# First stage of a hybrid decoder step in a new order: projections among the norms and gates, value products tile by tile, K and V gathered in turn, states among the last sample

**Trace summary.** One profiled execution on the slowest core, in us unless ns is written; L12 is line 12 of the kernel. 1 busy time (PEld: TensorE's weight loads), 2 busy tenths in 40 slices (PEclk: granted clock), 3 DMA queues, 4 the chain that ended last, 5 costly groups with the idle time before them and its releaser, 6 DMA issues.

```text
span 4064.4 us, 41979 instructions
## 1 busy us (share of the span) xinstructions
PE 2927.4 (72%) x12200; PEld 1434.6 (35%) x12200; DVE 2819.0 (69%) x6758; ACT 906.6 (22%) x1933; POOL 2252.2 (55%) x2286
## 2 busy tenths in 40 slices
PE   5968888898478788875877779985767666445545
PEld 3545555565434334421333335441213322001111
DVE  6576872133686677778867777777886678877773
ACT  1424111242211144431111134442111110000000
POOL 1110110100376677777766666777776667667775
PEclk8978999999789887887888886877878888777777
DMA  6565895432799998999999999999999999999998
GB/s 248 180 265 215 365 388 184 152 97 80 283 387 411 407 359 327 370 375 399 381 410 410 407 384 336 384 357 364 408 392 410 410 409 399 369 402 394 409 409 327
DMA packets 420420, 1388.40 MB, mean 342 GB/s; under 512 B 46054, under 2 KB 122534, under 8 KB 407902
## 3 DMA queue, kind: packets, MB, share of 16 engines
q0 software_dynamic: 306432, 1216.48, 76.4%
q1 hardware_dynamic: 87534, 140.06, 9.9%
q10 hardware_dynamic: 26224, 29.15, 2.1%
HBM read 1332.98 MB, written 56.86 MB: 342 GB/s over the span
## 4 chain that ended last, share of the span: by engine, by line
DMA 23%; POOL 19%; PE 14%; issue 11%; DVE 9%; PEld 3%; DVEq 1%; ACT 1%; PEldq 0%; ACTq 0%; POOLq 0%; SPq 0%
POOL st_rows L1461 19%; DMA st_rows<-in_peer_v,st_expert_v 19%; PE st_ps_y L1884 4%; DMA st_rows<-in_peer_u,st_expert 3%; DVE st_rows L2189 3%; PE st_ps_q L1800 2%; PE st_ps_m L1810 2%; PE st_ps_m L1747 2%; PE st_ps_t L1781 1%; PE st_ps_m L1816 1%; DMA st_in_sb<-scr_o_sb 1%; PEld st_ps_t L1781 0%; PEld st_ps_y L1936 0%; PE st_ps_y L1899 0%; DVE st_rest L2073 0%
## 5 line engine op out<-in xcount | busy, mean ns | idle before, releaser
L1884 PE MATMUL st_ps_y<-st_rows,st_diag 128*32 128x512 f32 x4096 | 1114.5, 663 | 629.9 <-DMA st_rows<-in_peer_v,st_expert_v 604.8
L1461 POOL DMA_INDIRECT st_rows<-in_peer_v,st_expert_v x1024 | 1054.8, 1030 | 469.6 <-issue 281.3
L1461 POOL DMA_INDIRECT st_rows<-in_peer_u,st_expert x1024 | 1061.3, 1036 | 451.1 <-issue 289.3
L2189 DVE CUSTOM_DVE_ANT_0 st_rows<-st_rows,st_ps_m 128x1024 f32<-128x1024 f32 x624 | 745.8, 1220 | 324.1 <-DMA st_rows<-in_peer_u,st_expert 293.2
L1884 PEld LDWEIGHTS st_ps_y<-st_rows,st_diag 128*32 128x32 f32 x4096 | 207.0, 116 | 1499.4 <-DMA st_rows<-in_peer_v,st_expert_v 840.1
L2189 DVE CUSTOM_DVE_ANT_0 st_rows<-st_rows,st_h 128x1024 f32<-128x1024 f32 x400 | 475.5, 1221 | 76.3 <-DMA st_rows<-in_peer_u,st_expert 70.4
L602 PE MATMUL pd_ps<-pd_w,pd_xnT 128*128 128x256 f32 x1152 | 273.9, 398 | 23.2 <-ACT pd_stage L511 12.9
L424 POOL DMA_INDIRECT pd_kv<-in_cache_v,pd_rows x32 | 34.7, 1085 | 389.8 <-DVE pd_z L863 376.4
L602 PEld LDWEIGHTS pd_ps<-pd_w,pd_xnT 128*128 128x128 f32 x1152 | 227.0, 200 | 66.7 <-issue 34.5
L1839 PE MATMUL st_ps_q<-st_shared 128*128 128x128 f32 (+3 forms) x1024 | 238.2, 392 | 6.7 <-DMA st_shared<-in_w_pq_heads 3.2
L1839 PEld LDWEIGHTS st_ps_q<-st_shared 128*128 128x128 f32 x1024 | 178.6, 196 | 58.9 <-issue 9.5
(11 more groups left out here) (334 smaller groups left out, 4001.9 us busy)
## 6 DMA issues: line engine op xcount, KB each, us to landing
st_shared<-in_w_pq_heads SPq DMA_DIRECT2D x32, 1024.0 KB, 8.1
st_rows<-in_peer_u,st_expert POOLq DMA_INDIRECT x1024, 11.4
st_rows<-in_peer_v,st_expert_v POOLq DMA_INDIRECT x1024, 11.3
pd_w<-in_w_in SPq DMA_DIRECT2D x14, 1024.0 KB, 11.3
scr_proj<-pd_stage ACTq DMA_DIRECT2D x8, 1152.0 KB, 30.3
st_rows<-scr_factors SPq DMA_DIRECT2D x20, 416.0 KB
scr_score<-st_sc_out ACTq DMA_DIRECT2D x64, 130.0 KB
st_sc<-scr_score SPq DMA_DIRECT2D x64, 130.0 KB
```

What stands on the lines that cost most here:

```text
L1461: pool.indirect_dma_start(rows[n % R][:, :], None, src, bass.IndirectOffsetOnAxis(ap=idx, axis=0)).then_inc(row_loaded[n % R], 16)
L1884: ins = nc.tensor.matmul(ps_y[j * QUAD:(j + 1) * QUAD, c * 512:(c + 1) * 512], diag[k % 2][:, QS * j + q, :], rows[n % R][:, c * 512:(c + ...
L2189: nc.vector.tensor_tensor_reduce(out=rows[n % R][:, :], in0=rows[n % R][:, :], in1=hb, scale=1.0, scalar=0.0, op0=ALU.mult, op1=ALU.add, a ...
```

**Timings so far.**

- time, median of 3 runs: 4058.74 us (4054.81 to 4083.26)
- profiled execution, its own time: 4066.18 us
- its span in the trace: 4064.4 us
- mean granted TensorE clock: 0.829 of full speed
- PE, DVE, ACT, POOL busy: 2927.4, 2819.0, 906.6, 2252.2 us
- weight loads (PEld) busy: 1434.6 us
- HBM traffic: 342 GB/s over the span

**Task.**

```python
xp = layer_norm(concat([meta, x_prompt]), g, b); xs = layer_norm(x_sample, g, b)
q_sb, k_sb, v_sb, q_hg, f_hg, i_hg, g_hg = split(xn @ w_in)          # 1024 -> 7 x 512, f32
# gates of the recurrence, per head: forget factor, key, query
log_f = logaddexp(log(lb), log1p(-lb) + log_sigmoid(f_raw)); k = (1 - lb) * sigmoid(-f_raw); q = silu(q_raw) * HG_SCALE
# each sample: one query against 4,096 cached rows (K and V behind a page table) of 8 heads x 64
z = q . K * SB_SCALE + bias;  sp = softplus(z);  after = reverse_cumsum(sp) - sp
o = exp(log_sigmoid(z) - after) @ V
# each sample: one step of the recurrent state (4 heads x 128 x 128)
S = exp(log_f) * S + outer(k, i_hg);  o_hg = q @ S
```

**Patch.**

- The order of the column groups is new. The first I_HG group is projected row block by row block as soon as each block is normalised, and a second and third group of rows (V_SB, I_HG + 256) stand among the units of the two gate pairs.
- The places of the attention steps come from tables by unit: the sums (AFTER_UNIT), the logarithms and exponentials on ScalarE, and each V tile's product by itself (VALUE_UNIT). Four places stand behind the last unit.
- K tiles of the next sample and V tiles of this one are gathered in turn, and the ring of 5 buffers stays.
- VectorE does the gates in five smaller portions for each pair instead of three, reads the output of the previous sample earlier, and updates the states among the products of samples 6 and 7 and behind them.
- Loads, stores and waits follow the new order. No arithmetic is added or removed.

```diff
-COL_ORDER = (Q_SB, Q_SB + W_COLS, F_HG, Q_HG, I_HG, F_HG + W_COLS, Q_HG + W_COLS, I_HG + W_COLS,
-             K_SB, V_SB, K_SB + W_COLS, V_SB + W_COLS, G_HG, G_HG + W_COLS)
+COL_ORDER = (Q_SB, I_HG, Q_SB + W_COLS, F_HG, Q_HG, V_SB, F_HG + W_COLS, Q_HG + W_COLS, I_HG + W_COLS,
+             K_SB, V_SB + W_COLS, K_SB + W_COLS, G_HG, G_HG + W_COLS)
+AFTER_UNIT = (29, 48, 67, 75, 88, 100, 110, 113)
+VALUE_UNIT = ((38, 38, 38, 40), (52, 52, 52, 53), (70, 70, 70, 71), (79, 80, 82, 84), (92, 92, 93, 95), (104, 104, 105, 106),
+              (111, 111, 111, 112), (113, 113, 113, 113))
+LOG_UNIT = (24, 44, 60, 71, 82, 94, 106, 110)
+EXP_UNIT = (35, 49, 69, 78, 91, 102, 109, 110)
+O_UNIT = (48, 61, 79, 92, 103, 113, 113, 113)
+SLOT_TABLE = (((3, (0,)), (4, (1, 2)), (5, (3, 4)), (6, (5, 6)), (7, (7, 8))), ((8, (0,)), (9, (1, 2)), (10, (3, 4)),
+              (11, (5, 6)), (12, (7, 8))))
+STATE_UNIT = (106, 107, 109, 109, 110, 110, 111, 112)
+STATE_SLOT = (27, 28, 28, 29, 29, 30, 31, 32)
+NEW_ROWS_UNIT = 92
...
-    units = [("sample", 0, 0, 0), ("sample", 1, 0, 0)]
+    q_parts = [i for i, c0 in enumerate(COL_ORDER) if c0 < Q_SB + SB_WIDTH]
+    early = COL_ORDER.index(I_HG)
+    units = [("sample", i, part, 0) for part, i in enumerate(q_parts)] + [("rows", early, NB - 1, 0)]
+    for r in range(3):
+        units += [("rows", early, b, 0) for b in range(3 * r, min(3 * r + 3, NB - 2))]
+        units += [("turned", q_parts[0], c, r) for c in range(2)]
+    units += [("rows", early, NB - 2, 0)]
+    units += [("turned", q_parts[1], c, r) for r in range(3) for c in range(2)]
     f_groups = [i for i, c0 in enumerate(COL_ORDER) if F_HG <= c0 < F_HG + HG_WIDTH]
     q_groups = [i + 1 for i in f_groups]
     for i, c0 in enumerate(COL_ORDER):
-        if c0 < Q_SB + SB_WIDTH:
-            units += [("turned", i, c, r) for r in range(3) for c in range(2)]
-        elif i in f_groups:
+        if i in f_groups:
             heads = [(a, r) for a in range(2) for r in range(3)]
             units += [("f", i, *heads[0]), ("f", i, *heads[1])]
+            beside = [("rows", i + 2, b, 0) for b in range(NB)]
             for j in range(2, PAIR_ITEMS):
-                units += [("f", i, *heads[j]), ("q", i + 1, *heads[j - 2])]
-            units += [("q", i + 1, *heads[-2]), ("q", i + 1, *heads[-1])]
-        elif i not in q_groups:
+                units += [("f", i, *heads[j]), ("q", i + 1, *heads[j - 2]), beside[j - 2]]
+            units += [("q", i + 1, *heads[-2]), beside[4], ("q", i + 1, *heads[-1])] + beside[5:]
+        elif i > f_groups[-1] + 2:
             units += [("rows", i, b, 0) for b in range(NB)]
-    needs = [{"sample": 0, "turned": min(3 * u[3] + 3, NB - 1)}.get(u[0], NB - 1) for u in units]
+    needs = [{"sample": 0, "turned": min(3 * u[3] + 3, NB - 1), "rows": (u[2] + 1) % NB if u[1] == early else NB - 1}.get(u[0], NB - 1) for u in units]
     item_of = lambda n: PAIR_ITEMS * (f_groups + q_groups).index(units[n][1]) % (2 * PAIR_ITEMS) + 3 * units[n][2] + units[n][3]
...
-    VALUES_AT = {f0 + 16: 0, f1 + 1: 1}
-    for s, t in enumerate((72.5, 80.8, 89, 97.2, 102), 3):
-        AFTER_AT[unit_at(t)] = s
-    for s, t in enumerate((68.2, 76, 84.3, 92.5, 100.7, 104.8), 2):
-        VALUES_AT[unit_at(t)] = s
-    STORE_O_AT = {unit_at(t): s for s, t in enumerate((47.5, 69, 77, 86, 94, 102, 107))}
-    state_at = [106 + 2 * b for b in range(NS)]
-    STATE_AT = {unit_at(t): b for b, t in enumerate(state_at)}
-    STORE_S_AT = {unit_at(t + 2.5): b for b, t in enumerate(state_at)}
-    LOAD_S_AT = {unit_at(t): b for b, t in enumerate([101 + b for b in range(4)] + [109.5 + 2 * b for b in range(4)])}
-    NEW_ROWS_AT = unit_at(99)
-    SLOTS_AT = {n + 8 * p: (p, slots) for p in range(2) for n, slots in ((3, (0, 1, 2)), (4, (3, 4, 5)), (5, (6, 7, 8)))}
...
-    tile_k = lambda s, g: GROUPS * (2 * s - 1 if s > 0 else 0) + g
-    tile_v = lambda s, g: (GROUPS * (2 * s + 2) if s < NS - 1 else GROUPS * (2 * NS - 1)) + g
+    GATHERS = [("k", 0, g) for g in range(GROUPS)]
+    for s in range(NS):
+        late = [("k", s + 1, g) for g in range(GROUPS) if s + 1 < NS]
+        GATHERS += late[0:2]
+        for g in range(GROUPS):
+            GATHERS += [("v", s, g)] + late[g + 2:g + 3]
+
+    tile_k = lambda s, g: GATHERS.index(("k", s, g))
+    tile_v = lambda s, g: GATHERS.index(("v", s, g))
...
-                    for j in range(2):
-                        sp.wait_ge(stage_stored[j], 32)
+                    for j, stored in I_STORED:
+                        sp.wait_ge(stage_stored[j], stored)
...
-            load_w(1)
+            load_w(q_parts[1])
             load_x(2)
+            load_w(early)
...
-            for n in range(len(units)):
+            for n in range(N_UNIT + LATE):
                 if n in LOAD_W_AT:
                     load_w(LOAD_W_AT[n])
-                if n in LOAD_Q_AT:
-                    load_q(LOAD_Q_AT[n])
+                for s in at(AFTER_UNIT, n):
+                    if s + 2 < NS:
+                        load_q(s + 2)
...
-                if n in STORE_O_AT:
-                    store_o(STORE_O_AT[n])
-                if n in STORE_S_AT:
-                    store_state(STORE_S_AT[n])
-                if n in LOAD_S_AT:
-                    load_state(LOAD_S_AT[n])
+                for s in at(O_UNIT, n):
+                    store_o(s)
+                for b in at(STATE_UNIT, n):
+                    if b >= 2:
+                        store_state(b - 2)
+                    if 2 <= b < NS - 2:
+                        load_state(b + 2)
+                if n == NEW_ROWS_UNIT:
+                    for b in range(4):
+                        load_state(b)
...
-            for g in range(GROUPS):
-                gather(tile_k(0, g), pages["k"], 0, g)
-            for s in range(NS):
-                if s + 1 < NS:
-                    for g in range(GROUPS):
-                        gather(tile_k(s + 1, g), pages["k"], s + 1, g)
-                for g in range(GROUPS):
-                    gather(tile_v(s, g), pages["v"], s, g)
+            for n, (kv_name, s, g) in enumerate(GATHERS):
+                gather(n, pages[kv_name], s, g)
...
+                if n == evicts_from[i] and i in STAGED[4:6]:
+                    act.wait_ge(factors_ready, PAIR_ITEMS * (STAGED.index(i) - 3))
+                if n == evicts_from[i] and i in STAGED[2:]:
...
-            for n in range(len(units)):
-                while done <= needs[n]:
+            for n in range(N_UNIT + LATE):
+                while n < N_UNIT and done <= needs[n]:
                     turned(done)
                     done += 1
...
+                if n < N_UNIT:
+                    projected(n)
                 if n - 1 in key_units:
                     turned_keys(key_units.index(n - 1))
-                if n + 3 in AFTER_AT:
-                    logs(AFTER_AT[n + 3])
-                if n + 1 in VALUES_AT:
-                    exps(VALUES_AT[n + 1])
+                for s in at(LOG_UNIT, n):
+                    logs(s)
+                for s in at(EXP_UNIT, n):
+                    exps(s)
...
-            def values(s):
-
-                pe.wait_ge(w_ready, s + 1)
-                if s > 0:
-                    pe.wait_ge(o_read, s)
-                for g in range(GROUPS):
-                    n = tile_v(s, g)
-                    pe.wait_ge(kv_loaded[n % R], 16 * (n // R + 1))
-                    for k in range(RUN):
-                        j = 32 * (k % 4)
-                        ins = nc.tensor.matmul(ps_o[j:j + SB_HEADS, :], wt[s % 2][:, g, :, k], kv[n % R][:, k * SB_WIDTH:(k + 1) * SB_WIDTH],
-                                               start=(g == 0 and k < 4), stop=(g == GROUPS - 1 and k >= RUN - 4), skip_group_check=True)
-                    ins.then_inc(kv_used[n % R], 1)
-                pe.drain().then_inc(o_ready, 1)
-                pe.sem_inc(v_done, 1)
+            def values(s, g):
+
+                if g == 0:
+                    pe.wait_ge(w_ready, s + 1)
+                    if s > 0:
+                        pe.wait_ge(o_read, s)
+                n = tile_v(s, g)
+                pe.wait_ge(kv_loaded[n % R], 16 * (n // R + 1))
+                for k in range(RUN):
+                    j = 32 * (k % 4)
+                    ins = nc.tensor.matmul(ps_o[j:j + SB_HEADS, :], wt[s % 2][:, g, :, k], kv[n % R][:, k * SB_WIDTH:(k + 1) * SB_WIDTH],
+                                           start=(g == 0 and k < 4), stop=(g == GROUPS - 1 and k >= RUN - 4), skip_group_check=True)
+                ins.then_inc(kv_used[n % R], 1)
+                if g == GROUPS - 1:
+                    pe.drain().then_inc(o_ready, 1)
+                    pe.sem_inc(v_done, 1)
...
+            for n in range(N_UNIT + LATE):
+                if n < N_UNIT:
+                    while done <= needs[n]:
+                        turn(done)
+                        done += 1
+                    project(n)
...
```

(92 more changed lines are left out.)

**After the run.** The kernel now needs 2.5% less time.

| | before | after |
|---|---|---|
| time, median of 10 runs | 4065.7 us | 3967.33 us |
| profiled execution, span | 4064.4 us | 3977.5 us |
| end of the first stage in the trace | 755.2 us | 654.8 us |
| rest of the span | 3309.2 us | 3322.7 us |

The ratio is 0.975, with a 95% interval of 0.9723 to 0.9778: 98 us by the medians, faster. The first stage became 100.4 us shorter. The rest of the span differs by 13.5 us in this pair; over the profiled executions of the eight kernels here it lies between 3294.7 and 3327.1 us, so nothing is read from that difference.

A forecast was written before the change was run, and what follows sets the result against it. It took TensorE's in-order list to end the first stage, with the second stage unchanged. Savings of 75 + 35 less a 30 us tail gave 80 us, a first stage of about 675 us and 3980 us in all, range 3935 to 4045.

The forecast's parts named there:

- TensorE's in-order list of work ends the first stage: First stage, about 755 us: leftover projections on TensorE end it, so what the stage saves should come off the whole.
- 75 us from filling TensorE's holes: First stage: 27 row units, 103 us of TensorE work, move forward into earlier idle time, which takes some 75 us.
- 30 us for an uncovered tail: End of first stage: softmax, four V tiles and output of the last sample, covered by projections before, cost some 30 us.
- 35 us from TensorE's idle time before value products: First stage: value products placed tile by tile save half of the 70.8 us TensorE idles before them, 35 us.
- they pay only once VectorE ends last: First stage: gathering K and V in turn cuts VectorE's 43.3 us wait for K, paying only once VectorE ends last.
- The other side, single value tiles that stall TensorE: In-order queues: 32 value tiles each wait 4 us, losing 128 us against 110 gained; about 4105 us; chance of slower 0.09.

**Why the prediction was right on the whole, and where its sum was wrong.**

The prediction said that TensorE's in-order list of work ends the first stage. It did, and the main cause of the gain is that the list's last row units are now done before VectorE's last K tile instead of long behind it. In the kernel before, VectorE had reduced its last K tile at 621.6 us, and the stage ended at 755.2: for 133.6 us the row units and the steps placed between them came off TensorE's list. With 18 of the last row units cut to an eighth of their products, and nothing else touched, the kernel took 61 us less and the stage 50.5 less. After the change the last row unit is done at 576 us instead of 740, VectorE's last K tile at 618.8, and the stage ends 36.0 us behind that. The row units cost TensorE about the same as before, 266.2 us against 273.9, so it is their place that counts. The saving of the stage, 100.4 us, equals the measured 98 within the scatter of the rest.

The Trainium skill (Perfetto Trace Analysis, Optimization Strategy) says that a kernel whose most-contended engine changes over time may gain by interleaving those regimes. The trace agrees: from 200 to 300 us of the kernel before VectorE was the busier engine (77.5 us against TensorE's 58.4), from 650 to 700 us TensorE (48.2 against 6.4), and with row units placed earlier the stage ended 47.1 us sooner.

Taking the parts away one after the other splits the stage's 100.4 us, in this order: the order of the projections, with the tables of places, the gate portions and the earlier outputs that go with it, brings the end from 755.2 to 708.1 us (47.1); the gathers in turn and the single value tiles on top of it to 666.9 (41.2); the state steps among the last samples to 654.8 (12.1).

- **75 us from filling TensorE's holes, less 30 us for an uncovered tail: both mis-sized, and the difference near by luck.** The prediction counted work moved off the end of TensorE's list as time, and put the tail, the last sample's steps, behind that list; no row gave the 30 us. With the new order of the projections alone the row units ended 138 us earlier, at 602 us instead of 740, but the stage's end came 106 us behind them instead of 15.5. That is 138 less 91, or 47 us, where the sum had 45. The list no longer set the end: VectorE reduced its last K tile at 635.5 us, and the last sample and the eight state rounds, now behind the row units, took another 72.6.
- **35 us from TensorE's idle time before value products: this step failed.** The idle time did fall over the whole change, from 70.8 to 14.0 us, by more than the half that was counted. But the gathers in turn and the single value tiles without the rest changed nothing clear of the scatter (ratio 1.0011, 0.998 to 1.0042), and left 60.2 us of that idle time. With the projections moved, and the states behind the last sample in both kernels, the two parts brought 41.2 us of the stage, through waits of VectorE: for K tiles 46.4 us became 27.3, for the stores of the gates' factors 45.3 became 35.2, and 10.2 for the sums went, while 3.6 for ScalarE's gates became 12.3. That is 30.7 us in all, and VectorE's last K tile came 31.8 us earlier. The prediction said of the gathers in turn that they pay only once VectorE ends last, and put nothing in the sum for it, though VectorE did end last.
- **Both parts are needed together.** The changed kernel took 4012 us with the gathers by four again and 4017 us with a sample's value products together again, beside 3967 (by the ratios to the kernel before, 38 and 51 us more); VectorE's last K tile came 32 to 34 us later. A ring of five buffers is refilled in one order: a K gather stands behind the V gather ahead of it, and that behind a buffer still held by a tile that waits for its product. It fits that GpSimd waited 187.6 us instead of 117.3 for TensorE to free a buffer with the products together, and 518.1 instead of 376.7 for VectorE with the gathers by four. That this is why each part needs the other was not isolated further; waits for other things than K take a share as well (with the gathers by four, 47.2 us instead of 35.6 for the stores of the factors).
- **The tail in the whole change: the size about right, the place not.** It is 36.0 us, but from VectorE's last K tile at 618.8 us to the barrier, not from the end of TensorE's row units at 576.
- **State steps: left out of the sum.** Moved back behind the last sample they cost 12.1 us of the stage, and 18 us by the medians, with intervals that overlap. Behind, they leave the last K tile at 603.8 us and a tail of 63.1; among the last samples the K tile comes 15.0 us later and the tail is 27.1 shorter. The 70.6 us that VectorE waited for them before was mostly time for the projections placed between: a round took 9.4 us with two row units in it (7.1 us) and takes 4.1 without.
- **The other side, single value tiles that stall TensorE, did not come.** The idle time before all 32 tiles is 14.0 us.

So the total came out near, 3980 us forecast and 3967 measured, in part by luck: two terms were off by about as much, one rested on TensorE's idle time where VectorE's waits decided, and the state steps were missing.

**What to carry to other kernels.**

When one engine's list ends a stage, what moving its work forward can bring is capped by where the next chain ends: read that end first, with what must follow it, then count how much work there is to move. Here VectorE's last K tile was done at 621.6 us, against a stage's end at 755.2, and with only the projections reordered the last sample and the state steps behind that tile took 72.6 us; the list ended 138 us earlier and the stage 47.1. Changes that speed the second chain can measure as nothing alone (here a ratio of 1.0011) and be worth almost as much as the first part (41.2 us beside 47.1) once it is in; so test them on top of it. Where K and V share one ring, the order of the gathers and the places of their users are one decision: with either one undone the stage ended 36 us or more later.

**What the runs showed of the hardware.**

Most of the gathers' issues on GpSimd take 0.95 us. One that starts inside VectorE's product of a K tile with the query ends only some 0.8 us behind that product: eight of the 64 in the kernel after do, and take 1.34 to 4.88 us. In the timeline after:

```profile
444.34 4.41 DVE L872 TENSOR_TENSOR pd_kv<-pd_kv,pd_q_now 128x4096 f32<-128x4096 f32 x1
444.70 4.88 POOL L439 DMA_INDIRECT pd_kv<-in_cache_k,pd_rows  x1 [3.94 <-DVE pd_z L875]
```

The Trainium skill (SBUF — State Buffer, "SBUF: two separate sides") describes a pair of ports that VectorE, with two inputs from SBUF, and a GpSimd operation that reads SBUF take in turn for a whole instruction. The trace agrees with it here. The issues of V gathers take 48.2 us in all after the change and 34.8 before, with six of them over 1.5 us instead of one (K and V together, nine instead of three); what that costs by itself was not tried.

The granted TensorE clock of the second stage's second 50 us was 1.00 before, the level of 2.4 GHz, and 0.66 after, a mean between the levels of 1.2 and 2.4 GHz, with 341 and 240 matmuls done. The last 50 us of the first stage had TensorE busy for 35.2 us at a clock of 0.91 before, and for 26.8 us at 0.67 after:

```profile
805.20:855.20 50.00, 47.67 (x341) 31.00 (x339) 17.98 (x48) 22.31 (x51) 4.44 (x16) 1.00 0.20 56
```

```profile
704.80:754.80 50.00, 48.09 (x240) 30.95 (x239) 10.56 (x30) 17.60 (x39) 3.33 (x12) 0.66 0.16 43
```

Whether this gives back some of the gain stays open: with only the projections reordered the clock was 0.66 in the same place, and the rest of that span, 3308.5 us, was no longer than before.

The state rounds without row units between them ran at the lower level: with only the projections reordered the granted clock was 0.50, or 1.2 GHz, over the last five rounds (673.07 to 693.62 us), behind a stretch from 600 to 650 us in which TensorE was busy for 15.7 of 50 us at 0.70. The round of 9.4 us before, with two row units in it, ran at 1.00. What the 4.1 us of a round would be at 2.4 GHz was not tried.
